# Fill of a hybrid decoder trunk: own buffers for the second tile's x, another way to the first tile's 1/rms

## What was changed

Tile 1's four row groups get a buffer each (`row0` to `row3`), and the second half of its transposed x gets four more places (two new buffers, `tha` and `thb`). The new buffers share memory with `hT2`, `ya1` and `yb1`, which are written later. SyncE issues these loads right behind those of tile 0, without a wait; the first half of tile 1's transposed x still waits for its buffers. Tile 0's squares are added up on VectorE, so that one matmul with ones is left of eight; 1/rms is exp(-0.5 ln(mean + eps)) on ScalarE in place of Sqrt there and a reciprocal on VectorE.

```diff
-        hT = [sb("hT%d" % i, [128, 8, T], BF16) for i in range(3)]
-        ya = [sb("ya%d" % i, [128, 8, T], BF16) for i in range(2)]
-        yb = [sb("yb%d" % i, [128, 4, T], BF16) for i in range(2)]
+        with ExitStack() as s0:
+            rows = [s0.enter_context(nc.sbuf_tensor("row%d" % i, [128, D], F32)) for i in range(4)]
+            xT1 = [s0.enter_context(nc.sbuf_tensor("xTb%d" % i, [128, T], F32)) for i in range(2)]
+        hT2, ya1, yb1 = sb("hT2", [128, 8, T], BF16), sb("ya1", [128, 8, T], BF16), sb("yb1", [128, 4, T], BF16)
+        hT = [sb("hT%d" % i, [128, 8, T], BF16) for i in range(2)] + [hT2]
...
+            xT1 = [x[:] for x in xT + xT1 + [tha, thb]]
...
 (SyncE)        def load_xin(i):
                     seq, r0 = rows2(i)
-                    if i == 4:
+                    if i < 8:
+                        e.dma_start(out=rows[i - 4][:], in_=x_d[seq, r0:r0 + U, :]).then_inc(d_row[i - 4], 16)
+                        return
+                    if i == 8:
                         filled1(e, "rb", 0)
                     else:
                         e.wait_ge(a_ss, i - 4)
...
-                    u = 8 * (j - 1) + i
-                    e.wait_ge(v_h, u + 1 if u < 4 else u + 5)
-                    e.dma_start(out=xT[u % 4][:], in_=xT_d[j, :, i, :]).then_inc(d_xT[u % 4], 16)
+                    if j == 1 and i >= 4:
+                        e.dma_start(out=xT1[i], in_=xT_d[1, :, i, :]).then_inc(d_xT1[i - 4], 16)
+                        return
+                    if i >= 4:
+                        e.wait_ge(v_h, 8 * j + i - 3)
+                    elif j >= 3:
+                        e.wait_ge(v_h, 8 * j + i - 3)
+                    else:
+                        e.wait_ge(v_h, 8 * j + i - 7)
+                    e.dma_start(out=xT[i % 4][:], in_=xT_d[j, :, i, :]).then_inc(d_xT[i % 4], 16)
...
                 for i in range(8):
                     load_xT(0, i)
-                load_xin(4)
-                for i in range(4):
+                for i in range(4, 8):
+                    load_xin(i)
+                for i in (4, 5, 6, 7, 0, 1, 2, 3):
                     load_xT(1, i)
+                load_xin(8)
                 for q in range(LAST + 1):
...
-                    if q in SQUARES and SQUARES[q] + 1 < 4 * NT:
+                    if q in SQUARES and 8 <= SQUARES[q] < 4 * NT - 1:
                         load_xin(SQUARES[q] + 1)
-                    if q == 6:
-                        for i in range(4, 8):
-                            load_xT(1, i)
...
 (TensorE)
-                for i in range(8):
-                    e.wait_ge(a_s0, i + 1)
-                    ins = e.matmul(bank[:], lhsT=ones[:], rhs=sq0[i % 2], start=(i == 0), stop=(i == 7))
-                    ins.then_inc(pe_s0 if i < 7 else full, 1)
+                e.wait_ge(v_s0, 7)
+                e.matmul(bank[:], lhsT=ones[:], rhs=rbc[:], start=True, stop=True).then_inc(full, 1)
...
 (ScalarE)      for i in range(8):
                     e.wait_ge(d_xT0[i], 16)
-                    if i >= 2:
-                        e.wait_ge(pe_s0, i - 1)
-                    e.activation(out=sq0[i % 2], in_=xT0[i], func=AF.Square).then_inc(a_s0, 1)
+                    if i >= 3:
+                        e.wait_ge(v_s0, i - 2)
+                    e.activation(out=sq0[i % 2] if i else rbc[:], in_=xT0[i], func=AF.Square, scale=D ** -0.5).then_inc(a_s0, 1)
                 bank = filled1(e, "rb", 0)
                 e.wait_ge(v_zero, 6)
-                e.activation(out=rbc[:], in_=bank[:], func=AF.Sqrt, scale=1.0 / D, bias=col(EPSC)).then_inc(a_rb, 1)
+                e.activation(out=rbc[:], in_=bank[:], func=AF.Ln, bias=col(EPSC)).then_inc(a_ln, 1)
+                e.wait_ge(a_ln, 1)
+                e.activation(out=rbc[:], in_=rbc[:], func=AF.Exp, scale=-0.5).then_inc(a_rb, 1)
...
 (VectorE)
-                e.wait_ge(a_rb, 1)
-                e.reciprocal(out=rbc[:], in_=rbc[:]).then_inc(v_rc, 1)
-                e.wait_ge(v_rc, 1)
+                for i in range(1, 8):
+                    e.wait_ge(a_s0, i + 1)
+                    if i >= 2:
+                        e.wait_ge(v_s0, i - 1)
+                    e.tensor_tensor(out=rbc[:], in0=rbc[:], in1=sq0[i % 2], op=ALU.add).then_inc(v_s0, 1)
                 for i in range(8):
                     norm(0, i)
...
+                        if g == 4:
+                            e.wait_ge(v_h, 16)
```

More of the change, by code:

```diff
@@ L119, in build_program @@
         w_p = [sb("w_p%d" % i, [128, 12, 128], BF16) for i in range(3)]
-        hT = [sb("hT%d" % i, [128, 8, T], BF16) for i in range(3)]
-        ya = [sb("ya%d" % i, [128, 8, T], BF16) for i in range(2)]
-        yb = [sb("yb%d" % i, [128, 4, T], BF16) for i in range(2)]
+        with ExitStack() as s0:
[3 more added lines that the diff above has]
+        hT = [sb("hT%d" % i, [128, 8, T], BF16) for i in range(2)] + [hT2]
+        ya = [sb("ya0", [128, 8, T], BF16), ya1]
+        yb = [sb("yb0", [128, 4, T], BF16), yb1]
         tha = sb("tha", [128, T], F32)
@@ L190, in build_program @@
         full2 = sems("qs_full", NB2)
-        d_cst, d_xin, d_xT0 = sem("d_cst"), sem("d_xin"), sems("d_xT0_", 8)
+        d_cst, d_xin, d_xT0, d_row, d_xT1 = sem("d_cst"), sem("d_xin"), sems("d_xT0_", 8), sems("d_row", 4), sems("d_xT1_", 4)
         d_xa, d_ga, d_xb, d_gb = sems("d_xa", 4), sems("d_ga", 4), sems("d_xb", 2), sems("d_gb", 2)
@@ L198, in build_program @@
         p_idf, v_rk, v_zero, v_cst, a_sp, v_ch, v_id = [sem(n) for n in "p_idf v_rk v_zero v_cst a_sp v_ch v_id".split()]
-        a_s0, pe_s0, v_rc = sem("a_s0"), sem("pe_s0"), sem("v_rc")
+        a_s0, v_s0, a_ln = sem("a_s0"), sem("v_s0"), sem("a_ln")
         a_ss, p_rs, p_dg, a_rb, v_h = sem("a_ss"), sem("p_rs"), sem("p_dg"), sem("a_rb"), sem("v_h")
@@ L679, in square @@
                 def square(i):
-                    e.wait_ge(d_xin, 16 * (i - 3))
-                    e.activation(out=xin[:], in_=xin[:], func=AF.Square,
+                    if i < 8:
+                        e.wait_ge(d_row[i - 4], 16)
+                        x = rows[i - 4]
+                    else:
+                        e.wait_ge(d_xin, 16 * (i - 7))
+                        x = xin
+                    e.activation(out=x[:], in_=x[:], func=AF.Square,
                                  accum_out=stat1[:, 0, i // 4, i % 4:i % 4 + 1]).then_inc(a_ss, 1)
@@ L808, in norm @@
                 def norm(j, i):
-                    if i == 0 and j >= 1:
+                    if i == 0:
                         e.wait_ge(a_rb, j + 1)
-                    u = 8 * (j - 1) + i
                     if j == 0:
@@ L815, in norm @@
                         src = xT0[i]
-                    else:
-                        e.wait_ge(d_xT[u % 4], 16 * (u // 4 + 1))
-                        src = xT[u % 4][:]
+                    elif j == 1 and i >= 4:
+                        e.wait_ge(d_xT1[i - 4], 16)
+                        src = xT1[i]
+                    else:
+                        e.wait_ge(d_xT[i % 4], 16 * (2 * j - 2 + i // 4 if j >= 2 else 1))
+                        src = xT[i % 4][:]
                     e.scalar_tensor_tensor(out=hT[j % 3][:, i, :], in0=src, scalar=col(G1 + i), in1=rbc[:], op0=ALU.mult,
```

## What the kernel has to compute

```python
def reference(x, p, ...):                      # x: (16, 2048, 1024) float32
    h = rmsnorm(x, norm_g)                     # x * rsqrt(mean(x*x) + 1e-6) * g
    z = h @ W_in                               # 1024 -> 5120 columns
    xa, ga, xb, gb, ma, mb = split(z)          # 1024, 1024, 512, 512, 1024, 1024
    ya = rg_lru(causal_depthwise_conv4(xa)) * silu(ga)
    yb = scale * group_linear(multi_window_mean(xb) - xb) * silu(gb)
    merged = sigmoid(ma) * (ya @ P_lru) + sigmoid(mb) * (yb @ P_pool)
    x = x + merged @ W_out
    x = x + sigmoid(rmsnorm(x) @ W_pg) * (p @ W_pe)
    return rmsnorm(x)
```

## Baseline

| | before |
|---|---|
| time, median of 3 runs | 1144.17 us (1143.5 to 1144.66) |
| profiled execution: its own time | 1142.05 us |
| its span (slowest core; all cores) | 1140.5 us (1128.3 to 1140.5) |
| busy: TensorE, VectorE, ScalarE, GpSimd | 93%, 73%, 63%, 35% |
| TensorE busy in 0 to 30 us, 45 to 60, 60 to 75 | 12.65, 6.67, 9.60 us |
| share of the DMA engines in 0 to 75 us | 0.97 to 1.07 |
| first matmul on tile 0's hT, on tile 1's | 30.84 us, 119.49 us |

### Its profile

The page is one execution under the profiler, slowest core; times in us unless marked ns, Lnnn a source line. Parts: engine busy times, 40 slices in busy tenths (PEclk is TensorE's granted clock), DMA queues, the critical chain, the costliest instruction groups (busy, mean ns, idle before and its releaser), DMA issues.

```text
span 1140.5 us, 19314 instructions; the slowest of 8 cores (1128.3 to 1140.5 us)
## 1 busy us (share of the span) xinstructions
PE 1059.7 (93%) x4968; PEld 482.9 (42%) x4968; DVE 828.7 (73%) x1165; ACT 715.1 (63%) x1133; POOL 403.5 (35%) x642
## 2 busy tenths in 40 slices
PE   4576699999999999999999999999989999999994
PEld 1232244444444444444444444444434444444442
DVE  1557788877877887877897788768425777777775
ACT  2567777876767787777777677766213555555553
POOL 6144344352443424434334242242002233333331
PEclk8688799999999999999999999999999999999998
DMA  9996334518345541332223221111662455555542
GB/s 176 200 196 121 91 95 118 142 56 148 98 125 75 149 120 56 99 123 67 75 81 105 62 69 38 56 38 56 207 227 70 155 174 176 169 161 170 174 142 77
DMA packets 70332, 135.12 MB, mean 118 GB/s; under 512 B 6080, under 2 KB 34880, under 8 KB 69824
## 3 DMA queue, kind: packets, MB, share of 16 engines
q1 hardware_dynamic: 58256, 112.74, 30.8%
q0 software_dynamic: 11824, 21.11, 13.0%
q10 hardware_dynamic: 144, 0.04, 0.0%
HBM read 126.65 MB, written 33.03 MB: 140 GB/s over the span
## 4 chain that ended last, share of the span: by engine, by line
PE 61%; DVE 11%; DMA 9%; issue 8%; ACT 5%; POOL 4%; DVEq 1%; SPq 0%; ACTq 0%; POOLq 0%
PE ps L560 54%; DMA xT<-xT 4%; DVE th L965 3%; DVE xr L956 3%; ACT junk L803 3%; PE ps L599 2%; DVE xr L968 2%; DMA xin<-x 2%; POOL stat L425 2%; POOL stat L428 2%; PE qs L644 2%; DMA w_p<-scr_wp 1%; DMA be<-xT 1%; PE qs L658 1%; DVE hT L819 1%
## 5 line engine op out<-in xcount | busy, mean ns | idle before, releaser
L560 PE MATMUL ps<-hT,w_f_sb 128*128 128x512 bf16 x1536 | 368.7, 391 | 17.6 <-DVE hT L819 17.1
L560 PEld LDWEIGHTS ps<-hT,w_f_sb 128*128 128x128 bf16 x1536 | 153.7, 100 | 210.9 <-issue 41.0
L560 PE MATMUL ps<-hT,w_m_sb 128*128 128x512 bf16 x1024 | 233.3, 381 | 4.3 <-DVE sgb L879 4.3
L856 DVE SCALAR_TENSOR_TENSOR bx<-xs,cst,bx 128x512 f32<-128x512 f32 x192 | 157.2, 819 | 9.5 <-ACT bx L720 8.8
L512 POOL TENSOR_SCALAR be<-be 128x512 f32<-128x512 f32 x64 | 68.2, 1066 | 245.1 <-ACT be L748 237.9
L560 PEld LDWEIGHTS ps<-hT,w_m_sb 128*128 128x128 bf16 x1024 | 100.3, 98 | 126.4 <-issue 6.6
L560 PE MATMUL ps<-ya,w_p 128*128 128x512 bf16 x512 | 122.6, 383 | 2.9 <-DMA w_p<-scr_wp 2.9
L658 PE MATMUL qs<-w_pg_sb,x1nT 128*128 128x512 bf16 x512 | 121.0, 379 | 2.6 <-ACT x1nT L791 2.6
L890 DVE SCALAR_TENSOR_TENSOR bx<-bx,be 128x512 f32<-128x512 f32 x64 | 44.1, 689 | 104.9 <-ACT be L725 104.9
L644 PE MATMUL qs<-w_out_sb,mI 128*128 128x512 bf16 x512 | 115.5, 379 | 1.5 <-DVE thb L865 1.3
L716 ACT ACTIVATE xs<-ps 128x512 f32<-128x512 f32 x64 | 38.1, 595 | 116.5 <-PE ps L560 116.5
(11 more groups left out here) (102 smaller groups left out, 1694.5 us busy)
## 6 DMA issues: line engine op xcount, KB each, us to landing
w_p<-scr_wp SPq DMA_DIRECT2D x56, 384.0 KB, 3.3
xr<-x SPq DMA_DIRECT2D x32, 512.0 KB, 4.3
y<-xr SPq DMA_DIRECT2D x32, 512.0 KB, 2.6
xT<-xT SPq DMA_DIRECT2D x60, 256.0 KB, 5.1
xin<-x SPq DMA_DIRECT2D x28, 512.0 KB, 4.2
m_scr<-mT SPq DMA_DIRECT2D x64, 128.0 KB, 1.7
mI<-m_scr SPq DMA_DIRECT2D x16, 512.0 KB, 5.1
w_f_sb<-w_in POOLq DMA_DIRECT2D x12, 512.0 KB, 33.9
```

The costliest lines, as they stand in the source:

```text
L560: ins = e.matmul(bank[:], lhsT=w[:, k, :], rhs=src[:, k, :], start=(k == 0), stop=(k == nk - 1))
L856: e.scalar_tensor_tensor(out=bx[q % 4], in0=xs[:, tap:tap + T], scalar=col(CW + tap * 8 + s), in1=bx[q % 4], op0=ALU.mult, op1=ALU.add).th ...
```

## On the chip

Change in run time: -1.2%.

The changed kernel takes 1131.83 us (median of 4 runs, 1128.6 to 1132.89) against 1144.41 us of the kernel before (4 runs): a ratio of 0.9884, 95% interval 0.9861 to 0.9907, or 12.6 us less. The profiled execution took 1132.09 us, its slowest core 1130.5 us (1140.5 us before).

The account below looks back on a forecast made before the run. TensorE was taken to bound the steady part, so time saved in the fill comes off the end: 3.2 + 13.6 = 16.8 us, one held back, 1144.2 - 16 = 1128 us, with 1119 to 1137 eight times in ten.

Parts of the forecast that it names:

- TensorE bounds the steady part, so what the fill gives comes off the end: Whole kernel: a microsecond taken out of the fill of tiles 0 and 1 should come off the end.
- The start gives 3.2 us: Tile 0's 1/rms: table load and reciprocal go, one activation and a VectorE addition come; net about 3.2 us earlier.
- The rows give 9.8 us: ScalarE's two waits for rows 5 and 6, held by the one buffer to be squared, vanish: 9.8 us.
- The late xT gives 3.8 us: VectorE's wait for the second half of tile 1's transposed x, issued late by SyncE, vanishes: 3.8 us.
- the 16.8 us: Sum of the forecast gains in the fill: 3.2 us from the start plus 13.6 us from rows and transposed x.
- "Own buffers": Tile 1's loads of rows and transposed x: with own buffers all are asked for in the first microseconds, about 13.6 us.
- One microsecond held back for late weights: Weight loads: x competes earlier, about 5 us of DMA time, taken as mostly hidden; one microsecond held back.
- The strongest way to the other side: 4 MB of x delay weights by 14 us, tile 0's steps and merge weights wait; 1147 us, slower 0.06.

## Afterwards

### Why the prediction was right, and where its sizes were off

The main cause of the 12.6 us: tile 1's preparation was held by two waits, one behind the other, ScalarE's for the rows of tile 1 in steps 1 and 2, and VectorE's for the second half of its transposed x (xT) in step 6, and the change takes both away at once. With the row buffers alone the kernel took 0.9993 of the time before (interval 0.9976 to 1.0011), with the new start and the row buffers 0.9977 (0.9956 to 0.9998), and with xT in time as well 0.9884. With the places for xT alone it took 1.0078 (1.0048 to 1.0108), but there the early xT doubled the wait for rows (9.4 to 19.1 us, mean of the cores); what xT in time gives alone, without this, was not measured.

At tile 1's first matmul the gain is 11.5 us: 2.9 from the start, 9.4 from the rows and 1.1 from xT, less 1.9 lost between steps 4 and 5. The 1.1 us more in the time lie within its interval.

- **TensorE bounds the steady part, so what the fill gives comes off the end.** Right for the change as a whole: tile 1's first matmul came 11.5 us earlier (118.8 to 107.3 us, mean of the cores), and the time fell by 12.6 us. It did not hold in each part: with the row buffers alone tile 1 came 3.6 us earlier, and the time fell by 0.8 us at an interval from 2.7 us less to 1.3 us more. Why is open.
- **The start gives 3.2 us.** Right: 2.9 us at the first matmul on tile 0's hT (32.1 to 29.1 us). Made alone it gave 2.3 us there and 1.7 us of the time (0.9985, 0.9972 to 0.9999); the wait for rows grew from 9.4 to 11.0 us.
- **The rows give 9.8 us.** Right in size: TensorE's matmul for the gates in step 4 came 12.3 us earlier (75.7 to 63.3 us), 9.4 us of it beyond the start; with the row buffers alone it was 9.6 us. What the prediction didn't say is that most of this is lost without the next term: with the buffers alone the wait for xT grew from 2.9 to 9.4 us (mean of the cores), and tile 1 came only 3.6 us earlier.
- **The late xT gives 3.8 us.** This is the term that was mis-sized, in a way that has two sides. On top of the other two parts it kept 7.7 us (tile 1 at 115.0 us without it, 107.3 us with it): with the rows on time VectorE needed xT earlier, and xT did not come earlier by as much. With the row buffers alone its load went out 8.2 us earlier, but took 11.9 us to land instead of 6.4. In the sum, which takes both waits as they stood, it brought only 1.1 us: step 7's gates matmul came 10.4 us earlier and tile 1 11.5 us (six cores for step 7).

  Of the 3.8 us, 0.9 is the choice of the core: the wait is 3.8 us in the slowest core and 2.9 us on the mean of the eight. Most of the rest went to GpSimd. Free of its wait, VectorE now works beside GpSimd's window sums and takes 5.4 us for three instructions that took 2.9 us before, when the sums were done. Before, it was two multiplications that stood beside the sums (2.2 us, now 1.4 us), so the net loss is 1.7 us (means of the cores). With those sums cut to 47 columns, and the rest of them left out, the three took 2.8 us, and tile 1 followed step 7 after 10.0 us in place of 12.7; in the time this could not be seen (0.9883 against 0.9884 of the kernel before). The Trainium skill, page SBUF — State Buffer, section Who interferes with whom, says that a VectorE instruction with two SBUF inputs contends with a GpSimd instruction that reads SBUF; the trace agrees, with 1.54 us beside an add and 0.74 us without.
- **What else is missing of the 16.8 us.** From step 4 to step 5 1.9 us were lost again (12.3 us earlier to 10.5), a loss that the prediction had no term for. A chain leads there from the end of row 7's sum on ScalarE to the last of GpSimd's `dgr`, whose matmuls TensorE runs next; it took 6.5 us before and 7.3 us after (mean of the cores), which is 0.8 us. TensorE lost the other 1.1 us behind it: from its first matmul on `dgr` to the gates matmul of step 5 it took 5.3 us before and 6.4 us after. Its granted clock differs there from core to core (its levels are 1.2 and 2.4 GHz): after, the stretch took 7.1 us in the slowest core, at 0.64 of the full clock from 69 to 77 us and behind a wait of 3.64 us, and 4.4 us in core 3, at 1.00 from 68 to 74 us and behind a wait of 2.33 us. No run changed this stretch, so the loss is read, not tested.
- **"Own buffers" as the reason why xT comes early.** The prediction named SyncE's late issue, and an earlier issue is indeed enough; the places for xT are one cure and not the only one. With start and row buffers, and xT still in the four old buffers but issued ahead of row 9's load, the ratio was 0.9888 (0.9857 to 0.9920). Row 9's load waited for ScalarE's square of row 8, and behind it stood four loads whose buffers were all free 5.5 us before the first of them went out (88.5 and 93.95 us). Issued at 85.5 us instead, they still took 9.9 us to land, and VectorE waited 1.7 to 3.1 us, against 9.6 to 11.3.
- **One microsecond held back for late weights.** Not needed: the weight blocks landed 43.9 us after their issue instead of 33.9, and no matmul waited for one. Not all of the 10 us is the price of early x: with the new start alone, which moves no load ahead, they landed after 40.7 us in the profiled core (35.6 to 42.1 in the eight). When less x was loaded early the kernel was not faster (0.9977). Nor did all 4 MB go out in the first microseconds: the first half of xT, 1 MB, still waited for its buffers, to 28.2 us (30.8 before).
- **The strongest way to the other side** was that the early x would delay the weights. The weights did land 10 us later, but nothing waited for them. The harm that early loads can do here is another one: with xT loaded early and the rows still through one buffer, row 5 stood behind 2 MB of x in its own queue and landed after 22.0 us, and tile 1 started 10.4 us later than before. In the change the rows go first, and ScalarE waits for none.

### What to carry to other kernels

Of two waits in one chain, the second shows in the trace only what the first leaves of it. So a cure of the first can measure as nothing (here 0.9993 with the row buffers alone), and its worth is seen only when the second is cured as well. A load that waits in an in-order issuer holds every load behind it; look for a load whose own buffer is free before buying it a new one, since here an exchange of a few lines was worth as much as the new places. And give early loads to one queue in the order in which they are needed: what is loaded too early stands in front of what is urgent. And where an engine is freed of a wait, look at what it will then run beside.

### What the runs showed of the hardware

Two findings were not in the prediction. A 512 KB row took 22.0 us to land with 2 MB issued ahead of it in the same queue, against 12.3 us with 1 MB ahead, while the share of the DMA engines was 1.05 in both stretches. And beside four GpSimd additions of 1.06 to 1.53 us, VectorE instructions on other tiles took about twice as long (1.54 us instead of 0.74, the scan 2.29 us instead of 1.28).
